# A gated sum and a residual sum kept in PSUM, in an encoder layer split over eight cores

**Trace summary.** One profiled execution on the slowest core, in us unless ns is written; L12 is line 12 of the kernel. 1 busy time (PEld: TensorE's weight loads), 2 busy tenths in 40 slices (PEclk: granted clock), 3 DMA queues, 4 the chain that ended last, 5 costly groups with the idle time before them and its releaser, 6 DMA issues.

```text
span 535.7 us, 8761 instructions; the slowest of 8 cores (522.4 to 535.7 us)
## 1 busy us (share of the span) xinstructions
PE 492.7 (92%) x3482; PEld 464.5 (87%) x3482; DVE 271.7 (51%) x588; ACT 264.2 (49%) x455; POOL 245.2 (46%) x116
## 2 busy tenths in 40 slices
PE   2998989999959999998998699999999999999993
PEld 2886768999959989997888598899999999999993
DVE  0377880334585885226875823755556556500025
ACT  4655631321754622216782345566666666633343
POOL 0000003201334413236623357688888888798850
PEclk9999989999978999999999889999999999999997
DMA  8989965108321322104352424365655655665622
GB/s 210 300 263 277 284 195 155 48 0 276 112 80 45 117 75 76 45 0 119 102 170 97 141 84 153 122 202 178 207 179 178 196 175 180 198 162 194 194 80 80
DMA packets 23944, 79.64 MB, mean 149 GB/s; under 512 B 2880, under 2 KB 6368, under 8 KB 23520
## 3 DMA queue, kind: packets, MB, share of 16 engines
q1 hardware_dynamic: 23904, 79.09, 47.6%
HBM read 78.03 MB, written 1.05 MB: 148 GB/s over the span
## 4 chain that ended last, share of the span: by engine, by line
PE 61%; DMA 14%; DVE 11%; ACT 6%; POOL 4%; issue 2%; SPq 1%; DVEq 0%; ACTq 0%
PE psum L1165 35%; DMA w_raw<-in_weights 12%; PE psum L1189 9%; PE psum L1464 7%; PE psum L1226 5%; POOL w L473 4%; ACT w L907 2%; PE psum L1364 2%; DVE mixf L812 1%; DMA gates<-in_x_own 1%; DVE rt L590 1%; DVE q L663 1%; DVE hc L806 1%; PE psum L1354 1%; DMA bias<-in_bias 1%
## 5 line engine op out<-in xcount | busy, mean ns | idle before, releaser
L473 POOL TENSOR_TENSOR w<-w_raw,w 128x1024 fp32r<-128x1024 f32 x94 | 224.9, 2400 | 186.6 <-ACT w L907 186.4
L907 ACT ACTIVATE w<-w_raw 128x1024 fp32r<-128x1024 f32 x95 | 100.3, 1057 | 107.3 <-DMA w_raw<-in_weights 47.1
L1165 PE MATMUL psum<-h,w 128*128 128x258 f32 x1056 | 127.3, 282 | 1.5 <-POOL w L473 1.3
L1165 PEld LDWEIGHTS psum<-h,w 128*128 128x128 f32 x1056 | 126.7, 189 | 1.9 <-POOL w L473 1.9
L1189 PE MATMUL psum<-xg,w_raw 128*128 128x258 f32 x304 | 72.1, 398 | 15.4 <-ACT xg L934 9.7
L1189 PEld LDWEIGHTS psum<-xg,w_raw 128*128 128x128 f32 x304 | 59.9, 199 | 27.1 <-issue 17.6
L1464 PE MATMUL psum<-hid,w 128*128 128x256 f32 x528 | 62.0, 279 | 1.3 <-DVE w L509 0.6
L1464 PEld LDWEIGHTS psum<-hid,w 128*128 128x128 f32 x528 | 61.3, 188 | 1.9 <-POOL w L473 1.0
L1165 PE MATMUL psum<-hc,w 128*128 128x258 f32 (+1 forms) x408 | 56.7, 297 | 5.0 <-DVE hc L806 3.9
L1165 PEld LDWEIGHTS psum<-hc,w 128*128 128x128 f32 x408 | 53.8, 199 | 7.1 <-DVE hc L806 4.5
L835 DVE TENSOR_TENSOR upf<-psum,rstd 128x258 f32<-128x258 f32 x44 | 18.7, 426 | 48.4 <-PE psum L1165 48.1
(11 more groups left out here) (169 smaller groups left out, 600.0 us busy)
## 6 DMA issues: line engine op xcount, KB each, us to landing
w_raw<-in_weights SPq DMA_DIRECT2D x114, 512.0 KB, 3.8
st<-in_x_all SPq DMA_DIRECT2D x16, 512.0 KB, 9.7
bias<-in_bias SPq DMA_DIRECT2D x16, 220.0 KB, 3.0
comb<-in_x_outer SPq DMA_DIRECT2D x1, 1920.0 KB, 10.5
tab<-in_tab SPq DMA_DIRECT2D x1, 1040.0 KB, 8.7
gates<-in_x_own SPq DMA_DIRECT2D x2, 516.0 KB, 7.9
x<-in_x_own SPq DMA_DIRECT2D x1, 1032.0 KB, 5.1
out_y<-y SPq DMA_DIRECT2D x4, 256.0 KB, 2.5
```

The lines of the kernel that those rows point to most:

```text
L473: G.tensor_tensor(place(s, 1), source(s), f32(place(s, 0)), ALU.subtract).then_inc(w_tail, 1)
L907: nc.scalar.activation(place(s, 0), source(s), ACT.Copy).then_inc(w_head, 1)
L1165: last = mm(dst, left(x, k), right(z, k), start=start and n == 0 and (x, z) == SPLIT[0], stop=stop and n == len(ks) - 1 and (x, z) == SPLI ...
```

**Timings so far.**

| | us |
|---|---|
| median of 3 runs (536.5, 545.94, 546.77) | 545.94 |
| the profiled execution | 537.87 |
| its span on the slowest core, core 1 | 535.7 |
| spans of the 8 cores | 522.4 to 535.7 |
| TensorE busy | 492.7 (92% of the span) |
| VectorE busy | 271.7 (51%) |
| ScalarE busy | 264.2 (49%) |
| GpSimd busy | 245.2 (46%) |

**Reference program.**

```
h     = rms_norm(x, norm1_g)
proj  = h @ w_in                                  # u_f, q, k, v, g
g     = sigmoid(g.reshape(b, s, 2, 1024) + b_gate)
mixed = g[:, :, 0] * (fourier_mix(u_f) @ w_fa)
      + g[:, :, 1] * (neighbourhood_attention(q, k, v, rpb) @ w_nb)
x     = x + mixed @ w_out
h2    = rms_norm(x, norm2_g)
up    = depthwise_conv_seq(h2 @ w_up, conv_w, conv_b)
val, gate = split(up, 2)
x     = x + (silu(gate) * val) @ w_down
return rms_norm(x, final_g)
```

**Change tried.** Both sums stay where TensorE left the product. In the mixing, VectorE multiplies and adds in place in PSUM; head and tail are taken from PSUM, and `mixf` is gone. In the residual, VectorE adds `x2` into the PSUM tile; head, square and tail are taken from there, and ScalarE writes the sum back to `x2` (a new copy for each tile, which signals `x2_kept`), since the second residual needs it. A bank is now free only after the tail: TensorE waits for `mix_tail` where it waited for `mix_f`, and for `h2_tail` where it waited for `x2_done`. The tail of `h2` waits for `x2_kept` where it waited for `h2_head`.

```diff
-            mixf = alloc(ctx, "mixf", [P, 2, HALO])
...
-                V.tensor_tensor(hc[:, 1, m], mixf[:, m % 2], f32(hc[:, 0, m]), ALU.subtract).then_inc(mix_tail, 1)
+                V.tensor_tensor(hc[:, 1, m], ps[:, tile_bank("nb", m), 0:HALO], f32(hc[:, 0, m]),
+                                ALU.subtract).then_inc(mix_tail, 1)
...
-                after(V.tensor_tensor(gate[:, KD + m], ps[:, tile_bank("nb", m), 0:HALO], gate[:, KD + m], ALU.mult))
-                V.tensor_tensor(mixf[:, m % 2], gate[:, m], gate[:, KD + m], ALU.add).then_inc(mix_f, 1)
+                mixed = ps[:, tile_bank("nb", m), 0:HALO]
+                after(V.tensor_tensor(mixed, mixed, gate[:, KD + m], ALU.mult))
+                V.tensor_tensor(mixed, mixed, gate[:, m], ALU.add).then_inc(mix_f, 1)
...
             for m in range(KD):
+                added = ps[:, tile_bank("out", m), 0:HALO]
                 dve.wait_ge(unit_done, FIRST["out"] + m + 1)
-                V.tensor_tensor(x2[:, m], ps[:, tile_bank("out", m), 0:HALO], x2[:, m], ALU.add).then_inc(x2_done, 1)
-                dve.wait_ge(h2_head, m + 1)
-                V.scalar_tensor_tensor(h2[:, 1, m], x2[:, m], g2[:, m:m + 1], f32(h2[:, 0, m]), ALU.mult,
+                V.tensor_tensor(added, added, x2[:, m], ALU.add).then_inc(x2_done, 1)
+                dve.wait_ge(x2_kept, m + 1)
+                V.scalar_tensor_tensor(h2[:, 1, m], added, g2[:, m:m + 1], f32(h2[:, 0, m]), ALU.mult,
                                        ALU.subtract).then_inc(h2_tail, 1)
...
-                    nc.scalar.activation(hc[:, 0, m], mixf[:, m % 2], ACT.Copy).then_inc(mix_head, 1)
+                    nc.scalar.activation(hc[:, 0, m], ps[:, tile_bank("nb", m), 0:HALO], ACT.Copy).then_inc(mix_head, 1)
             for m in range(KD):
                 act.wait_ge(x2_done, m + 1)
-                nc.scalar.activation(h2[:, 0, m], x2[:, m], ACT.Copy, scale=g2[:, m:m + 1]).then_inc(h2_head, 1)
+                added = ps[:, tile_bank("out", m), 0:HALO]
+                nc.scalar.activation(h2[:, 0, m], added, ACT.Copy, scale=g2[:, m:m + 1])
                 if m >= 2:
                     act.wait_ge(square_used, m - 1)
-                nc.scalar.activation(sq2[:, m % 2], x2[:, m], ACT.Square).then_inc(sq_done, 1)
+                nc.scalar.activation(sq2[:, m % 2], added, ACT.Square).then_inc(sq_done, 1)
+                nc.scalar.activation(x2[:, m], added, ACT.Copy).then_inc(x2_kept, 1)
                 head(FIRST["out"] + m + RING)
...
                 if m >= 4:
-                    pe.wait_ge(mix_f, m - 3)
+                    pe.wait_ge(mix_tail, m - 3)
                 last = branch(m, range(HEADS // 2 - 1 if m < 4 else 0, HEADS // 2))
...
                 if m >= 4:
-                    pe.wait_ge(x2_done, m - 3)
+                    pe.wait_ge(h2_tail, m - 3)
```

More of the change, by code:

```diff
@@ L238, in encoder @@
         nb_mm, mix_f, mix_head, mix_tail = (sem(s) for s in ("nb_mm", "mix_f", "mix_head", "mix_tail"))
-        x2_done, h2_head, h2_tail = sem("x2_done"), sem("h2_head"), sem("h2_tail")
+        x2_done, x2_kept, h2_tail = sem("x2_done"), sem("x2_kept"), sem("h2_tail")
         up_f, centred, conv_done, silu_done, prod_done, hid_head, hid_tail = (
```

**Effect.** Run time went down by 1.4%.

The changed kernel takes 529.99 us in the median of 10 runs (527.1 to 540.87), the kernel before 537.1 us in the median of 10 (534.12 to 546.77). The ratio is 0.9856, with a 95% interval of 0.9828 to 0.9884: 1.4% faster, which is 7.7 us of 537.1 (the two medians lie 7.1 us apart), within the 2% taken as no change. The forecast was 530 us, range 525 to 538.

What follows compares the result with a forecast made beforehand. It took TensorE's 6.6 us of waits and 2.5 us of halved clock, from VectorE stretched under GpSimd, as the bound. Core 1: 535.7 - 6.6 - 1.6 + 0.4 = 527.9; 528 plus 2.2 around makes 530 us, range 525 to 538.

Steps and rivals of the forecast that it cites:

- What bounds: Mixing: VectorE stretched 7.4 us under GpSimd's weight tails; TensorE loses 6.6 us waiting and 2.5 us at halved clock.
- the 44 cases of another stage: Feed-forward stage: 22 products in place in PSUM and 22 tails from PSUM, none stretched beside busy GpSimd.
- Add and tail cost 0.42 us from PSUM: Mixing: add and tail with one PSUM and one SBUF operand take 0.42 us each, without stretching.
- the fixed surcharge of 0.065 us: VectorE reading PSUM: 0.065 us more per instruction by the skill, some 1.6 us in sum; the prediction left it out.
- TensorE's wait for the tail: Mixing: tile 4 starts 1.3 us later, no later tail is late; first residual add comes 6.6 us earlier.
- The clock: Residual tiles of the `out` stage: TensorE stays at full clock, gaining 1.6 us on core 1, 0.3 on core 7.
- The norm: Behind the last residual tile: the new copy delays weight head, square root and norm, 0.4 us lost.
- The residual: Residual tiles: add in place and tail from PSUM cost what they cost now; ScalarE's copy adds about 0.37 us each.
- The weight units: Residual tiles: 1.97 us of slack covers the copy's delay of weight units; uncovered, 0.4 us per tile, 3 us.
- The sum: Whole kernel: core 1 ends at 527.9 us, core 7 at 527.3; 530 us in all, bounds 527 to 533.
- given back behind the stage: Rival, `out` stage: weight units are not ready for the earlier TensorE, half the gain goes; 534 us, chance 0.11.
- The stretching did not stay: Rival, mixing: PSUM forms are stretched too and banks are released later; 540 us, slower, chance 0.07.

Runs made afterwards that it cites:

- `norm_in_psum`: Against the changed kernel: the norm behind the residual has one PSUM operand in every two-tensor instruction and one instruction less; ratio 0.9825 to the kernel before.

**Why the prediction came out, point by point.**

- **What bounds.** Right: 7.4 us of stretching on VectorE, TensorE's waits and a halved clock behind it. The prediction argued the cause from the coincidence in the timeline and from the 44 cases of another stage; the runs above show it.
- **Add and tail cost 0.42 us from PSUM.** Right: 433 to 435 ns and 414 to 430 ns in the kernels with both, on all cores. The add takes 0.434 us in place in PSUM and 0.428 unstretched in SBUF, and the tail takes no longer from PSUM. So the fixed surcharge of 0.065 us that the prediction worked out from the Trainium skill ("VectorE: DVE Perf Modes", section "The TRN2 errata — SBUF-src ops pay a fixed extra latency per instruction") did not appear.
- **TensorE's wait for the tail.** Right: 1.36 us at one tile (1.3 predicted), and no other tail late. The mixing was to shrink by 6.6 us and shrank by 6.8 on cores 1 and 7; from the last multiplication to the first residual add it took 3.0 us, where 3.2 were predicted.
- **The clock.** The mechanism was right, the size was not. The term put seven residual tiles at 7 x 3.32 = 23.2 us; they took 22.6. The pace was read from tiles that have a sum of squares ahead of them, and the first of the seven intervals has none: 2.81 us from the first add (296.18) to the second (298.99). So the term gave 2.2 us on core 1 and 0.9 on core 7, where 1.6 and 0.3 were predicted.
- **The norm.** Predicted 0.4 us lost, measured 0.15: the stretch grew from 10.3 to 10.45 us and TensorE's wait from 1.32 to 1.50 us. The copy delayed the square root by 0.2 us, and the stop under GpSimd's run took up part of that: the run began 6.1 us behind the last residual add, as before (6.2), and ended 0.14 us later than before, being 0.2 us longer itself (2.59).
- **The residual.** The tail was to cost what it cost; it took 0.49 us, as predicted, but 0.65 before, which the prediction had overlooked. It changed nothing, as no engine waits for it.
- **The weight units.** The slack that was to cover the copy did: on core 1 GpSimd's tail at 304.82 ends at 307.20 and its tile starts at 308.94, 1.74 us later, where it was 1.97.
- **The sum.** 7.8 us were forecast for core 1 and 8.8 came, 6.5 for core 7 and 7.5 came: 1 us too little on both, from the mixing, the clock and the norm, all in one direction. That 530 us came out to the digit is luck: the terms were 1 us off, and the ten runs spread from 527.1 to 540.87. The ratio, 1.4% against a forecast of 1.5%, is the fairer measure. The 527 to 533 us given for the bounds do not come out of the terms: with the clock's 2.5 us and zero, core 1 would end at 529.2 and 531.7.
- **The rivals.** Nothing was given back behind the stage: from the first scaled `up` tile to the end the cores took 191.5 to 194.1 us, and 191.9 to 194.2 before. The stretching did not stay, so the later release cost only its 1.36 us.

**What to carry to other kernels.**

When VectorE and GpSimd work side by side, look for VectorE instructions whose longest case is near the length of a GpSimd instruction, and look at their operands: one of the two in PSUM was enough here, whatever the result's place. Cure all such instructions within the reach of a GpSimd run, or the stop only moves: curing the adds alone gave 1.2 of 6.8 us. And look at the granted clock behind a wait of TensorE: here the products ran at half clock behind waits of 2.66 and 2.35 us and at full clock behind a single one of 1.36 us.

**What the runs showed that had not been expected.**

- Each of GpSimd's four runs in the mixing stopped one VectorE instruction of two SBUF tensors, and behind the norm one of a single column was stopped too, 1.11 to 1.14 us in place of 0.16.
- It goes the other way too: where a VectorE instruction that reads SBUF twice had started 0.09 us earlier (324.82), GpSimd's run took 2.59 us in place of 2.40, and 2.57 to 2.60 on the eight cores; behind one with a PSUM operand (`norm_in_psum`) it took 2.40.
- The halved clock falls at different places on the cores, and with it gone they agree: 52.1 to 53.3 us in the three stretches before, 44.5 to 44.6 after.
